# A seventh hosted group: half of q computed by half-size products in the convolution stage

### What is the reference?

```python
h = rmsnorm(x, norm_g)
proj = jnp.einsum('bld,dn->bln', h, w_in)
(q, k, v, f_logit, z_att, u, gate_b, gate_c, z_conv,
 m_att, m_conv) = jnp.split(proj, _split_points(), axis=-1)
log_f = jax.nn.log_sigmoid((f_logit + b_f).astype(jnp.float32))
o_att = forgetting_attention(heads(q), heads(k), heads(v), log_f)
y_att = jnp.einsum('blc,cd->bld', o_att * jax.nn.silu(z_att), w_att_o)
o_conv = gate_b * short_conv(gate_c * u, conv_w)
y_conv = jnp.einsum('blc,cd->bld', o_conv * jax.nn.silu(z_conv), w_conv_o)
merged = jax.nn.sigmoid(m_att) * y_att + jax.nn.sigmoid(m_conv) * y_conv
return x + jnp.einsum('bld,de->ble', merged, w_out)
```

### What does the change do?

The first 1024 columns of q (the first four pairs of heads, `HOSTED_Q`) become a seventh hosted group. Its result is kept in a fourth plane of the DRAM buffer; in the attention stage ScalarE's queue loads 256 x 256 of it for a pair into `joined`, TensorE turns it by four transposes, and q is split from there. Those pairs have 8 units (k, v) where they had 12. A group takes 16 units, each with one step, and the evacuations after the A and B steps come one unit earlier. Before a group's second product, not its first, TensorE waits for the group before to have read its bank.

```diff
-N_CONV, N_F, N_ATT, N_OUT = 4 * PER, 2, 3 * PER, 2 * KT
+N_CONV, N_F, N_OUT = 4 * PER, 2, 2 * KT
+HOSTED_Q = PAIRS // 2
-GROUPS, GROUP_COLS = 6, 1024
-GROUP_UNITS = (CONV_UNITS - N_CONV) // GROUPS
+GROUPS, GROUP_COLS = 7, 1024
+GROUP_UNITS = 16
 A_AFTER = (0, 1, 2, 3, 4, 5, 6, 7)
-B_AFTER = (9, 10, 11, 12, 13, 14, 15, 16)
+B_AFTER = (8, 9, 10, 11, 12, 13, 14, 15)
...
+def n_att(i):
+    return (2 if i < HOSTED_Q else 3) * PER
...
-                col = (COL_MC, COL_MA, COL_Z)[g // 2] + g % 2 * GROUP_COLS
+                col = (COL_MC, COL_MA, COL_Z, COL_Q)[g // 2] + g % 2 * GROUP_COLS
...
-                g = group_at(n, A_AFTER[-1] + 2)
+                g = group_at(n, A_AFTER[-1] + 1)
...
-                g = group_at(n, B_AFTER[-1] + 2)
+                g = group_at(n, B_AFTER[-1] + 1)
...
+                    if j == 1 and i < HOSTED_Q:
+                        if i == 0:
+                            act.wait_ge(z_gated, PAIRS)
+                        else:
+                            act.wait_ge(q_turned, i)
+                        if i > 1:
+                            act.wait_ge(att_step, (i - 1) * ATT_STEPS)
+                        act.dma_start(joined[:], gates[3].rearrange("(t p) n -> p t n", p=P)[:, :, i * 2 * P:(i + 1) * 2 * P]
+                                      ).then_inc(q_landed, 16)
...
+                    if j == PER and i < HOSTED_Q:
+                        act.wait_ge(q_turned, i + 1)
+                        nc.scalar.copy(q_hi[:], q_turned_ps()).then_inc(kq_rounded, 1)
...
+                    if j == PER and i < HOSTED_Q:
+                        dve.wait_ge(kq_rounded, 2 * i + 2)
+                        nc.vector.tensor_tensor(q_lo[:], q_turned_ps(), q_hi[:].bitcast(F32), ALU.subtract
+                                                ).then_inc(q_split, 1)
...
                     if first:
                         pe.wait_ge(s_split, 1)
                         if g > 0:
-                            pe.wait_ge(c21_made, g)
+                            pe.wait_ge(u2_kept, g)
                     pe.wait_ge(w_split, RAW + c + 1)
                     product(p1, *h_piece(0, 2 * s), *one(left), start=first, stop=last_one)
+                    if first and g > 0:
+                        pe.wait_ge(c21_made, g)
                     product(p2, *h_piece(0, 2 * s + 1), *one(right), start=first, stop=last_one).then_inc(w_used, 1)
...
+                    if j == 3 and i < HOSTED_Q:
+                        pe.wait_ge(q_landed, (i + 1) * 16)
+                        pe.wait_ge(free[C], FREE_C["att"] + 3 * i - (1 if i > 0 else 0))
+                        for b in range(2):
+                            for t in range(2):
+                                last = nc.tensor.transpose(q_turned_ps()[:, b, t * P:(t + 1) * P],
+                                                           joined[:, t, b * P:(b + 1) * P], ident[:])
+                        last.then_inc(q_turned, 1)
```

More of the change, by code:

```diff
@@ L84, with projections_before, att_unit @@
 U_ATT = U_WC + N_BRANCH
-U_WA = U_ATT + N_ATT * PAIRS
+def n_att(i):
+    return (2 if i < HOSTED_Q else 3) * PER
+def projections_before(i):
+    return 2 * i + max(0, i - HOSTED_Q)
+def att_unit(i, j):
+    return U_ATT + projections_before(i) * PER + j
+U_WA = att_unit(PAIRS, 0)
 U_OUT = U_WA + N_BRANCH
@@ L107 @@
 A, B, C, E = 0, 2, 4, 6
-PROJECTIONS = 3
-K_OF, Q_OF, V_OF = range(PROJECTIONS)
+K_OF, Q_OF, V_OF = range(3)
 FREE_A = {"conv": 1, "wc": 1 + 2 * PAIRS, "att": 1 + 2 * PAIRS + NB // 2,
-          "wa": 1 + 2 * PAIRS + NB // 2 + PROJECTIONS * PAIRS // 2,
-          "out": 1 + 2 * PAIRS + NB + PROJECTIONS * PAIRS // 2}
+          "wa": 1 + 2 * PAIRS + NB // 2 + projections_before(PAIRS) // 2,
+          "out": 1 + 2 * PAIRS + NB + projections_before(PAIRS) // 2}
 FREE_B = FREE_A
@@ L118, in att_bank, with att_turn @@
 def att_bank(i, which):
-    return (A, B)[(PROJECTIONS * i + which) % 2]
+    return (A, B)[att_turn(i, which) % 2]
+def att_turn(i, which):
+    return projections_before(i) + (which if i >= HOSTED_Q or which == K_OF else which - 1)
 def att_free(i, which):
-    return FREE_A["att"] + (PROJECTIONS * i + which) // 2
+    return FREE_A["att"] + att_turn(i, which) // 2
 P1_BANK, P5_BANK, P7_BANK, P2_BANK = 4, 5, 6, 7
@@ L289, in hybrid_block @@
     sum_t0 = nc.alloc_sbuf_tensor_at("sum_t0", [P, 2, STEPS, P], F32, offset=o_at + KT * SEQ * 6)
-    gates = nc.dram_tensor("gates_dram", (3, SEQ, D), F32, kind="Internal").ap()
+    gates = nc.dram_tensor("gates_dram", (4, SEQ, D), F32, kind="Internal").ap()
     f_x = place("m", "f_x", [HEADS, TOK])
@@ L375, in hybrid_block @@
         q_split = sem("q_split")
+        q_landed, q_turned = sem("q_landed"), sem("q_turned")
         kq_rounded, v_rounded, p_rounded = sem("kq_rounded"), sem("v_rounded"), sem("p_rounded")
@@ L447, in z_turned_ps, with q_turned_ps, score_unit @@
             return ps[:, C, :].rearrange("p (b n) -> p b n", n=SEQ)
+        def q_turned_ps():
+            return ps[:, C + 1, :].rearrange("p (b n) -> p b n", n=SEQ)
+        def score_unit(i):
+            return 5 if i < HOSTED_Q else 9
         def f_weights(c):
@@ L468, in load, with load_stage @@
                 sp.dma_start(dst, src).then_inc(w_landed[c % RAW], 16)
-            def load_stage(first, sources):
-                per = PER * len(sources)
-                with sp.Fori(1, PAIRS + 1) as i:
+            def load_stage(first, pair, pairs, cols):
+                per = PER * len(cols)
+                with sp.Fori(1, pairs + 1) as i:
                     for j in range(per):
-                        w_k, col = sources[j // PER]
+                        col = cols[j // PER] + (pair - 1) * 2 * P
                         rows = slice(j % PER * UK, j % PER * UK + UK)
-                        load(i, per, first + j - per,
-                             w_k[:, rows, bass.ds(i * (2 * P) + (col - 2 * P), 2 * P)])
+                        load(i, per, first + j - per, w_in_k[:, rows, bass.ds(i * (2 * P) + col, 2 * P)])
             def load_natural(first, w_k):
@@ L529, in _ @@
             load_natural(U_WC, w_conv_k)
-            load_stage(U_ATT, [(w_in_k, COL_K), (w_in_k, COL_Q), (w_in_k, COL_V)])
+            load_stage(U_ATT, 0, HOSTED_Q, (COL_K, COL_V))
+            load_stage(att_unit(HOSTED_Q, 0), HOSTED_Q, PAIRS - HOSTED_Q, (COL_K, COL_Q, COL_V))
             load_natural(U_WA, w_att_k)
@@ L576, in _ @@
             pool.sem_inc(bias_made, 1)
-            with pool.Fori(0, PAIRS) as i:
+            for i in range(PAIRS):
                 pool.wait_ge(bias_landed, i * 16 + 16)
-                pool.wait_ge(free[C], i * 3 + FREE_C["att"])
+                if i > 0:
+                    pool.wait_ge(free[C], FREE_C["att"] + 3 * (i - 1) + 1)
                 for b in range(2):
@@ L826, in _ @@
             for i in range(PAIRS):
-                for j in range(1, N_ATT + 1):
-                    round_unit(None, 0, U_ATT + i * N_ATT + j + LEAD)
+                for j in range(1, n_att(i) + 1):
+                    round_unit(None, 0, att_unit(i, j) + LEAD)
+                    if j == 1 and i < HOSTED_Q:
[7 more added lines that the diff above has]
+                                      ).then_inc(q_landed, 16)
                     if j == 2:
@@ L836, in _ @@
                     if j == PER:
-                        act.wait_ge(w_used, RING + U_ATT + i * N_ATT + j)
+                        act.wait_ge(w_used, RING + att_unit(i, j))
                         bank = att_bank(i, K_OF)
                         nc.scalar.copy(k_hi[:], ps[:, bank:bank + 2, 0:TOK]).then_inc(kq_rounded, 1)
-                    if j == 2 * PER:
+                    if j == PER and i < HOSTED_Q:
+                        act.wait_ge(q_turned, i + 1)
+                        nc.scalar.copy(q_hi[:], q_turned_ps()).then_inc(kq_rounded, 1)
+                    if j == 2 * PER and i >= HOSTED_Q:
                         act.wait_ge(free[att_bank(i, Q_OF)], att_free(i, Q_OF) + 1)
                         nc.scalar.copy(q_hi[:], joined[:]).then_inc(kq_rounded, 1)
-                    if j == 11:
+                    if j == score_unit(i) + 2:
                         act.wait_ge(att_step, i * ATT_STEPS + 2)
@@ L851, in _ @@
                         last.then_inc(exp_done, 1)
-                    if j == 3 * PER:
-                        act.wait_ge(w_used, RING + U_ATT + i * N_ATT + j)
+                    if j == n_att(i):
+                        act.wait_ge(w_used, RING + att_unit(i, j))
                         bank = att_bank(i, V_OF)
@@ L1264, in _ @@
                 steps = i * ATT_STEPS
-                for j in range(1, N_ATT + 1):
-                    split_unit(None, 0, U_ATT + i * N_ATT + j + LEAD)
+                for j in range(1, n_att(i) + 1):
+                    split_unit(None, 0, att_unit(i, j) + LEAD)
                     if i > 0:
@@ L1274, in _ @@
                                                 ALU.subtract).then_inc(free[bank], 1)
```

(22 more changed lines are left out.)

### Where does the old version spend its time?

One profiled execution on the slowest core, in us unless ns is written; L12 is line 12 of the kernel. 1 busy time (PEld: TensorE's weight loads), 2 busy tenths in 40 slices (PEclk: granted clock), 3 DMA queues, 4 the chain that ended last, 5 costly groups with the idle time before them and its releaser, 6 DMA issues.

```text
span 1213.4 us, 18388 instructions
## 1 busy us (share of the span) xinstructions
PE 1196.0 (99%) x7225; PEld 1068.2 (88%) x7225; DVE 956.8 (79%) x1116; ACT 649.9 (54%) x865; POOL 35.7 (3%) x50
## 2 busy tenths in 40 slices
PE   7999999999999999999999999999999999999997
PEld 7998898898888988889888899999999999888885
DVE  6889988988989989989966546877787778755544
ACT  6666555556656566656555444444544554543532
POOL 1000000000000000000000010111011101000000
PEclk9999999999999999999999999999999999999999
DMA  6798898897898888888677866555655565765663
GB/s 215 217 299 279 268 295 268 272 302 258 272 291 286 269 293 282 271 302 265 196 240 262 269 187 182 149 171 168 208 153 172 152 204 164 224 207 178 214 227 114
DMA packets 181393, 280.40 MB, mean 231 GB/s; under 512 B 9312, under 2 KB 128176, under 8 KB 180912
## 3 DMA queue, kind: packets, MB, share of 16 engines
q1 hardware_dynamic: 172000, 263.78, 68.2%
q10 hardware_dynamic: 9312, 15.49, 4.1%
HBM read 270.83 MB, written 8.41 MB: 230 GB/s over the span
## 4 chain that ended last, share of the span: by engine, by line
PE 89%; DVE 8%; issue 1%; ACT 1%; DMA 0%; POOLq 0%; POOL 0%; SPq 0%; DVEq 0%; ACTq 0%
PE ps L1445 22%; PE ps L1447 22%; PE ps L1446 22%; PE ps L1459 13%; PE ps L1460 7%; DVE w_lo L1025 2%; DVE w_lo L1062 1%; DVE w_lo L1059 1%; DVE quads L1041 1%; DVE quads L1043 1%; DVE quads L1039 1%; DMA x_nat<-in_x 0%; PE ps L1468 0%; PE ps L1439 0%; PE ps L1613 0%
## 5 line engine op out<-in xcount | busy, mean ns | idle before, releaser
L909 DVE TENSOR_TENSOR w_lo<-w_raw,w_hi 128x1024 fp32r<-128x1024 f32 x197 | 239.7, 1235 | 99.1 <-ACT w_hi L603 98.4
L1445 PE MATMUL ps<-h,w_hi 128*128 128x258 f32 (+1 forms) x1024 | 294.2, 287 | 1.6 <-DVE w_lo L1025 0.9
L1446 PE MATMUL ps<-h,w_hi 128*128 128x258 f32 (+1 forms) x1024 | 291.7, 285 | 0.0
L1447 PE MATMUL ps<-h,w_lo 128*128 128x258 f32 (+1 forms) x1024 | 291.5, 285 | 0.0
L1459 PE MATMUL ps<-h,w_hi 128*128 128x512 f32 x768 | 273.3, 398 | 0.3 <-DVE w_lo L1025 0.3
L603 ACT CAST w_hi<-w_raw 128x1024 fp32r<-128x1024 f32 x198 | 203.3, 1049 | 112.6 <-PE ps L1447 65.6
L1460 PE MATMUL ps<-h,w_lo 128*128 128x256 f32 x768 | 215.4, 280 | 0.0
L1445 PEld LDWEIGHTS ps<-h,w_hi 128*128 128x128 f32 x1024 | 193.3, 189 | 5.4 <-issue 1.9
L1446 PEld LDWEIGHTS ps<-h,w_hi 128*128 128x128 f32 x1024 | 193.5, 189 | 1.9
L1447 PEld LDWEIGHTS ps<-h,w_lo 128*128 128x128 f32 x1024 | 193.4, 189 | 0.0
L1459 PEld LDWEIGHTS ps<-h,w_hi 128*128 128x128 f32 x768 | 144.2, 188 | 35.5 <-DVE w_lo L1025 1.0
(11 more groups left out here) (197 smaller groups left out, 1827.5 us busy)
## 6 DMA issues: line engine op xcount, KB each, us to landing
w_raw<-in_w_in SPq DMA_DIRECT2D x226, 512.0 KB, 4.8
quads<-in_w_in SPq DMA_DIRECT2D x144, 512.0 KB, 4.4
w_raw<-in_w_conv_o SPq DMA_DIRECT2D x32, 512.0 KB, 5.6
w_raw<-in_w_att_o SPq DMA_DIRECT2D x32, 512.0 KB, 4.8
w_raw<-in_w_out SPq DMA_DIRECT2D x32, 512.0 KB, 4.7
quads<-in_w_in SPq DMA_DIRECT2D x48, 256.0 KB, 4.7
gates_dram<-stage ACTq DMA_DIRECT2D x24, 256.0 KB, 4.8
gate_nat<-gates_dram ACTq DMA_DIRECT2D x8, 512.0 KB, 4.2
```

The lines of the kernel that those rows point to most:

```text
L909: nc.vector.tensor_tensor(w_lo[:, lo_slot(c), :], w_raw[:, c % RAW, :], w_hi[:, hi_slot(c), :].bitcast(F32), ALU.subtract).then_inc(w_spli ...
L1445: nc.tensor.matmul(dst, a_hi, b_hi, start=start, stop=False, skip_group_check=resumed)
L1446: nc.tensor.matmul(dst, a_hi, b_lo, start=False, stop=False, skip_group_check=resumed)
L1447: return nc.tensor.matmul(dst, a_lo, b_hi, start=False, stop=stop, skip_group_check=resumed)
```

### How long did it take before?

| | before |
|---|---|
| median of 3 runs | 1215.01 us (1214.58 to 1215.49) |
| profiled execution, time / span | 1215.36 us / 1213.4 us |
| TensorE busy (PE) | 1196.0 us, 99% |
| TensorE weight loads (PEld) | 1068.2 us, 88% |
| VectorE busy (DVE) | 956.8 us, 79% |
| ScalarE busy (ACT) | 649.9 us, 54% |
| granted TensorE clock | 0.996 of full |

### What was predicted before the run?

The prediction took TensorE as the bound (89% of the chain), with B steps already VectorE's. It summed -40 + 2 + 43 + 5 + 3 = +13 us, took a little off for overlap, and forecast 1225 us, range 1210 to 1239.

### Did it help?

The kernel now needs 1.6% more time.

The changed kernel takes 1235.1 us (median of 6 runs, 1234.03 to 1235.41), the kernel before 1215.34 us in the same runs. The ratio is 1.0163, with a 95% interval of 1.0153 to 1.0174: 1.6% slower. The profiled execution's span is 1233.7 us, against 1213.4 us before.

The account below looks back on a forecast made before the run.

Parts of the forecast that it names:

- the term for the waits in and behind the groups: Convolution stage: without the gaps VectorE no longer covers each group's end, some 0.5 to 1 us a group, 5 us in all.
- a B step is VectorE's: Hosted groups: a B step needs 5.7 us of VectorE against about 5.1 us of TensorE.
- VectorE's part of the chain: Stage where the change acts: 8% of the chain runs through VectorE, all in splits and weight sums of hosted groups.
- The prices of TensorE's work: Matmuls: about 205 and 111 ns a product from chain shares; 40 us leave attention, 34 us of hosted products come.
- By TensorE's work alone: Whole kernel: counting only TensorE's work, the change would gain 3 to 4 us.
- Two units fewer in a group: Convolution stage: about 5 us less a group, 85 us at best; seven groups instead of six make the stage +43 us.
- The group's end before the forget gate: After the last group: nothing hides the copy, additions and splits before the forget-gate product, 3 us.
- The attention: Attention stage: 40 us of q projection leave for four pairs, and 16 new transposes cost 2 us.
- for overlap: Whole kernel: a little taken off the sum of +13 us because costs overlap.
- The rival in the forecast: Group's end: VectorE's queue ahead covers it, the TensorE saving arrives whole, 1211 us; chance of any faster result 0.23.

### Why was the prediction wrong?

The direction was right, slower, and so was the engine; the size was not. Forecast was 1225 us, 10 us more; measured were 1235.1 us, 19.8 us more. Below, an A step is VectorE's and TensorE's work for three half-size products of a hosted group, a B step that for four; each comes after one unit of the convolution, and a pair is the convolution's work on two channel tiles (in the attention, two heads).

**The main cause.** In the convolution stage VectorE cannot keep TensorE supplied once a group takes 16 units with a step behind each. A group takes 86.67 us where the group before, less two units, makes 84.6 us; seven groups lose 14.5 us. With the new schedule alone, six groups as before and q untouched, the kernel took 14.6 us more than the kernel before. With three of VectorE's operations on a pair of channel tiles left out of the changed kernel, the time fell from 19.8 to 6.7 us above the kernel before.

**The step that failed** is the term for the waits in and behind the groups, "some 0.5 to 1 us a group, 5 us in all". It measured 2.1 us a group, 14.5 us in all. It was sought only at the group's end, where three additions and a copy come before the next splits. That wait exists, 0.6 us a group by the run that moved one of the additions to a later unit. But two more, longer ones lie inside the B steps: counted over the two matmul starts at each place, TensorE is 0.85, 1.06 and, at the end, 0.63 us late, 2.5 us a group; the kernel before lost about 0.5 us a group by the starts. The forecast saw that a B step is VectorE's (5.7 us against 5.1 us of TensorE) and yet charged nothing for it inside the steps, and it counted the step without the convolution's own work: five of VectorE's nine operations on a pair fall into B steps. By the starts a B step alone nearly balances, 5.47 us of VectorE against 5.6 us of TensorE; two operations of a pair, 1.3 us, put VectorE behind, and TensorE then waits 0.80 us for its next split.

Such steps are not new: in the kernel before, four or five of VectorE's operations on pairs fell into the B steps of each group, and in its first group the same two stretches of 6.79 us made TensorE wait for no split. What is gone is the reserve in front of them. The split ahead of the first B step now ends 2.2 us before TensorE needs it; before, with a unit that has no step in front, it was 2.0 to 4.1 us, and the two groups with the least, 2.0 and 2.5 us, were those with longer waits. That the missing units are the cause, and not the evacuations one unit earlier, is argued from this and not shown by a run; nor was a ring of more than five buffers tried. The forecast also read VectorE's part of the chain as hosted work alone, while its largest line, 2% of the span, splits the convolution's own units.

**The prices of TensorE's work** were too low on both sides. The forecast took 205 and 111 ns for the wide and the narrow product from their shares of the chain. By the starts of the matmuls they are 233 and 117 ns: in part of the time the chain ran through VectorE, so that its share leaves TensorE work out (and a share of 7%, rounded, is anything from 103 to 118 ns). The q projection that went is 128 x 350 ns = 44.8 us (forecast 40), the hosted group's 168 products at 0.23 us are 38.6 us (forecast 34), the 16 transposes at about 0.11 us 1.8 us (forecast 2). By TensorE's work alone the change is worth 4.4 us, where 3 to 4 were forecast: the difference came out right, the prices did not. The Trainium skill, Perfetto Trace Analysis, Identifying the Most-Contended Engine, says that the matmul busy share is not a good measure of how close a kernel is to roofline. The trace agrees in that TensorE shows as 97% busy here, with a wait that reads 0.80 us in the profile although the starts lie 0.96 us further apart than usual.

**Two units fewer in a group** were put at 5 us, so 85 us a group and 43 us for the stage. With the unit at 2.83 us they are 5.66 us, and the stage without waits would have grown by 7 x 84.6 - (6 x 90.26 + 4 x 2.83) = 39.3 us. This term was 4 us too high and hid part of the error in the waits.

**The group's end before the forget gate** was put at 3 us. TensorE stood still for 2.8 us there, nearly as forecast, but 1.6 us more were lost behind it at half the clock. With a shorter wait there the clock stayed up, but VectorE's next splits came last; the trace shows 1.2 us back, and the time, 1233.4 us, could not be told from the changed kernel's.

**The attention** was put at -40 + 2 = -38 us, and its stretch is 38.3 us shorter. The sum was right by luck, by two errors: 44.8 us of products went, 1.8 us of transposes came, and 4.5 us are new waits that the forecast did not have. In the pairs without a q projection the scores come after the sixth unit instead of the tenth, and in three of them TensorE waits 1.5 us for VectorE, which is still finishing the pair before in the same bank of PSUM. Moving the scores was not tried. The terms as measured add up to -38.3 + 39.3 + 14.5 + 4.4 = 19.9 us; for the 3 us that the forecast took off its sum of 13 "for overlap" nothing in the trace speaks.

The rival in the forecast, that VectorE's queue ahead would cover the group's end and the TensorE saving would arrive whole (1211 us), is refuted for this schedule. With the three operations of a pair left out, one addition at the group's end made later and the shorter wait before the forget gate, the time was 1215.7 us, a ratio of 1.0009 to the kernel before. So with VectorE's lateness in the convolution stage taken away, by leaving out work that the kernel needs, the change neither costs nor brings more than 0.2%. Worked out from the terms, 4.4 us of TensorE work are saved and 4.5 us are new waits in the attention.

### What carries over to other kernels?

Work that is moved into the gaps of another stage must be priced on the engine that feeds the busy one, step by step: a stage in which TensorE is busy all the time and VectorE 92% of it (77.5 of 84 us), as here before the change, can hold steps in which VectorE falls behind, and free steps are its reserve. Where two repeating patterns are laid over each other, find the steps in which the heavy work of both meets, and how far ahead the feeding engine is when they begin; whether equal periods are worse than unequal ones was not shown here. And where a kernel is limited by matmuls, take a product's price from the distance between starts, not from busy times or shares of a chain that changes engines.

### What did the runs show of the hardware?

After TensorE had stood still for 2.8 us at the end of the convolution stage, its granted clock in the next 4 us was 0.57, so for most of that time it ran at the lower of its two levels, 1.2 instead of 2.4 GHz; the forget gate's 32 small products took 5.4 us from first to last start instead of 3.8 us. In the run with the shorter wait, TensorE's pauses there were 0.7 and 0.9 us and the granted clock stayed at 1.00. The Trainium skill, TensorE: Matmul & The Clock Gate, Part 1: The HAM clock gate, says that the throttled clock is the default and that activity releases it. The trace agrees as far as it goes: the pause of 2.8 us was paid for a second time, with 1.6 us.
